# Modulation rows of a decoder layer: gathered and transposed on chip, written to DRAM by one transfer

## The diff under test

The four vectors are gathered as 32 neighbouring columns of `der` (the third is now copied there), TensorE transposes them to 32 rows of 128 numbers in a free part of bank 7, VectorE copies the rows to SBUF, and one transfer writes 32 rows of 512 bytes. The vectors are made after the first block whose last group comes after group 157 (block 18, before: 21); the copy of the rows follows block 19; the transpose stands in TensorE's order after the fourth group of block 19.

```diff
-        der = sbt(st, "der", 32, F32)
+        der = sbt(st, "der", 40, F32)
...
+                MROW = sbt(ph, "MROW", 128, F32)
...
+                        last_group.append(len(groups) - 1)
+
+                MOD_BLOCK = next(b for b in range(len(blocks)) if last_group[b] > 157)
+                MOD_ROWS_GROUP = last_group[MOD_BLOCK] + 4
...
-                    sp.wait_ge(s_der2, 4)
-                    for v, (src, c0) in enumerate([(der, 8), (der, 16), (modT, 24), (der, 24)]):
-                        sp.dma_start(out=bass.AP(d_bc, v * 1024, [[1, 128], [128, 8]]), in_=src[:, c0:c0 + 8],
-                                     allow_slow_non_contiguous=True).then_inc(s_bcw, 16)
+                    sp.wait_ge(s_mrow, 1)
+                    sp.dma_start(out=bass.AP(d_bc, 0, [[128, 32], [1, 128]]), in_=MROW[0:32, 0:128]).then_inc(s_bcw, 16)
+                    sp.wait_ge(s_bcw, 16)
...
                         pe_pv(g)
                         if mod_due(g):
                             pe_mod(16 + g // 5, 7)
+                        if g == MOD_ROWS_GROUP:
+                            pe_mod_rows()
...
-                    dve.tensor_tensor(der[:, 24:32], modT[:, 40:48], smalls[:, C_GOF:C_GOF + 8], ALU.mult).then_inc(s_der2, 1)
+                    dve.tensor_copy(der[:, 24:32], modT[:, 24:32]).then_inc(s_der2, 1)
+                    dve.tensor_tensor(der[:, 32:40], modT[:, 40:48], smalls[:, C_GOF:C_GOF + 8], ALU.mult).then_inc(s_der2, 1)
+
+                def dve_mrow():
+                    dve.wait_ge(s_modrow, 1)
+                    dve.tensor_copy(MROW[0:32, 0:128], PS[7][0:32, 128:256]).then_inc(s_mrow, 1)
+
+                def pe_mod_rows():
+                    pe.wait_ge(s_der2, 5)
+                    pe.matmul(PS[7][0:32, 128:256], der[:, 8:40], ident_f, is_transpose=True).then_inc(s_modrow, 1)
...
-                        if b == 21:
+                        if b == MOD_BLOCK:
                             dve_der2()
+                        if b == MOD_BLOCK + 1:
+                            dve_mrow()
...
-                    sp.wait_ge(s_bcw, 64)
+                    sp.wait_ge(s_bcw, 16)
```

More of the change, by code:

```diff
@@ L203, in build_nc @@
                 s_gcum = sem("pe_gate_sums")
+                s_modrow = sem("pe_mod_rows")
+                s_mrow = sem("dve_mod_rows")
                 s_s = sem("pe_scores")
@@ L209, in build_nc @@
                 G_CS, G_END = 20, 24
-                groups, blocks = [], []
+                groups, blocks, last_group = [], [], []
                 for h in range(8):
```

## The computation

```python
mod = silu(c) @ w_ada + b_ada
sh1, sc1, gt1, sh2, sc2, gt2 = split(mod, 6)
h = rmsnorm(x, g_pre_mix) * (1 + sc1) + sh1
z = h @ w_in
fox_o = forgetting_attention(z)          # 8 heads, causal, 2048 positions
mlstm_o = gated_mlstm(z)                 # 4 heads
x = x + gt1 * rmsnorm(concat(fox_o, mlstm_o) @ w_out, g_post_mix)
h = rmsnorm(x, g_pre_ffn) * (1 + sc2) + sh2
ua, ub = split(causal_dwconv(h @ w_up), 2)
x = x + gt2 * rmsnorm((silu(ua) * ub) @ w_down, g_post_ffn)
```

## Where the time went without the edit

| what | before |
|---|---|
| time, median of 3 runs (range) | 1052.14 us (1051.38 to 1054.82) |
| profiled execution, slowest of 8 cores (span) | 1050.4 us |
| spans of the cores | 1044.7 to 1050.4 us |
| TensorE / VectorE / ScalarE busy, whole span | 88% / 64% / 50% |
| reciprocal of a block (L607) | 32 of 3,355 ns |
| DMA packets under 512 bytes, whole span | 7,840 of 40,269 |
| DMA packets under 512 bytes, from 225 to 345 us | 4,321 of 5,721 |
| instruction packets (two queues), from 225 to 345 us | 10 |

### Profiler output for the unedited kernel

The page is one execution under the profiler, slowest core; times in us unless marked ns, Lnnn a source line. Parts: engine busy times, 40 slices in busy tenths (PEclk is TensorE's granted clock), DMA queues, the critical chain, the costliest instruction groups (busy, mean ns, idle before and its releaser), DMA issues.

```text
span 1050.4 us, 15846 instructions; the slowest of 8 cores (1044.7 to 1050.4 us)
## 1 busy us (share of the span) xinstructions
PE 923.5 (88%) x5237; PEld 444.0 (42%) x5237; DVE 671.4 (64%) x740; ACT 526.6 (50%) x849; POOL 298.0 (28%) x283
## 2 busy tenths in 40 slices
PE   0659998999679877975897799999999999999997
PEld 0224444554234353443343344444444444444443
DVE  6445637999676676868588477777777777222222
ACT  1135448999564554546599454444544545111111
POOL 5010011210002471475155244555433343100000
PEclk9789999999899988989899799999999999999999
DMA  9984018883603400213677144544322220242331
GB/s 179 182 216 87 2 15 132 112 122 41 1 9 57 106 2 11 31 25 58 202 224 240 28 79 81 81 80 72 60 41 41 41 40 4 87 152 100 120 121 61
DMA packets 40269, 87.75 MB, mean 84 GB/s; under 512 B 7840, under 2 KB 8096, under 8 KB 39936
## 3 DMA queue, kind: packets, MB, share of 16 engines
q0 software_dynamic: 21456, 41.59, 25.8%
q1 hardware_dynamic: 18736, 45.15, 14.8%
HBM read 111.12 MB, written 16.79 MB: 122 GB/s over the span
## 4 chain that ended last, share of the span: by engine, by line
PE 67%; DVE 12%; DMA 6%; ACT 6%; issue 5%; POOL 2%; SPq 1%; another core or an unknown queue 1%; DVEq 0%; ACTq 0%; POOLq 0%
PE ps L1304 29%; PE ps L1380 14%; DVE sb_BCE L607 6%; PE ps L797 6%; PE ps L331 3%; DMA sb_wa<-wada 3%; PE ps L409 3%; PE ps L424 2%; PE ps L809 2%; PE ps L339 2%; DMA sb_OT<-xT 2%; DVE sb_Ym L1089 1%; ACT sb_jkC L1218 1%; PE ps L1207 1%; ACT sb_jkC L1226 1%
## 5 line engine op out<-in xcount | busy, mean ns | idle before, releaser
L1304 PE MATMUL ps<-sb_BIGA,sb_AR 128*128 128x512 bf16 x1408 | 305.8, 380 | 0.0
L1337 DVE SCALAR_TENSOR_TENSOR sb_AR<-ps,sb_smalls,sb_AR 128x1024 f32<-128x1024 f32 (+2 forms) x176 | 225.6, 1283 | 87.8 <-ACT sb_AR L1313 77.6
L1304 PEld LDWEIGHTS ps<-sb_BIGA,sb_AR 128*128 128x128 bf16 x1408 | 138.2, 98 | 167.2 <-issue 2.2
L1313 ACT ACTIVATE sb_AR<-ps,sb_smalls 128x1024 f32<-128x1024 f32 x88 | 106.0, 1205 | 158.9 <-PE ps L1304 158.9
L1380 PE MATMUL ps<-sb_wd,sb_G 128*128 128x512 bf16 x704 | 152.1, 379 | 0.0
L488 ACT ACTIVATE sb_ptf<-ps 128x512 bf16<-128x512 f32 (+1 forms) x288 | 136.7, 712 | 17.7 <-PE ps L409 9.2
L607 DVE RECIPROCAL sb_BCE<-ps 64x512 f32<-64x512 f32 x32 | 107.4, 3355 | 33.7 <-DMA sb_KZ<-sb_BCE 18.0
L1291 POOL TENSOR_TENSOR sb_G<-sb_AR 128x2048 bf16<-128x2048 f32 x22 | 99.7, 4530 | 71.8 <-DVE sb_AR L1337 71.8
L409 PE MATMUL ps<-sb_AR,sb_KZ 128*128 128x512 bf16 (+1 forms) x320 | 109.0, 352 | 11.9 <-ACT sb_ptf L488 10.9
L424 PE MATMUL ps<-sb_ptf,sb_VA 128*128 128x512 bf16 (+1 forms) x320 | 107.5, 353 | 3.4 <-DVE sb_OT L609 3.2
L1380 PEld LDWEIGHTS ps<-sb_wd,sb_G 128*128 128x128 bf16 x704 | 68.9, 98 | 83.1
(11 more groups left out here) (169 smaller groups left out, 1110.7 us busy)
## 6 DMA issues: line engine op xcount, KB each, us to landing
sb_AR<-wup POOLq DMA_DIRECT2D x44, 256.0 KB, 3.8
sb_wa<-wada POOLq DMA_DIRECT2D x36, 256.0 KB, 4.9
sb_OT<-xT SPq DMA_DIRECT2D x4, 2048.0 KB, 17.8
sb_xtC<-x SPq DMA_DIRECT2D x16, 512.0 KB, 5.7
x1s<-sb_x1C SPq DMA_DIRECT2D x16, 512.0 KB, 6.2
sb_BIGA<-x1s SPq DMA_DIRECT2D x16, 512.0 KB, 4.1
out<-sb_BIGA SPq DMA_DIRECT2D x16, 512.0 KB, 2.9
sb_FW<-wfm POOLq DMA_DIRECT2D x24, 256.0 KB, 6.4
```

Of the source, the lines that this page charges most:

```text
L1304: ii = pe.matmul(PS[4 * (w % 2) + blk], W[w % 4][:, kc * 128:(kc + 1) * 128], hblk(kc, blk), start=(kc == 0), stop=(kc == 7))
L1313: act.activation(ACC[w % 3][:, hf * 1024:(hf + 1) * 1024], PSALL[:, o + hf * 1024: o + (hf + 1) * 1024], AF.Identity, bias=smalls[:, C_FCB ...
L1337: dve.scalar_tensor_tensor(ACC[w % 3][:, lo:hi], PSALL[:, o + lo - sh: o + hi - sh], smalls[:, C_FCW + ch * 3 + tap: C_FCW + ch * 3 + tap ...
```

## Measured

New time over old: 0.9939, so faster.

| | before | after |
|---|---|---|
| time, median | 1052.14 us | 1046.31 us (4 runs, 1046.04 to 1047.13) |
| ratio, 95% interval | 1 | 0.9939 (0.9924 to 0.9954) |
| profiled execution, slowest core (span) | 1050.4 us | 1044.5 us |
| DMA packets under 512 bytes, whole span | 7,840 | 3,696 |

What follows compares the result with a forecast made beforehand. The prediction took VectorE, ScalarE and TensorE as all nearly full in the attention stage, with ScalarE's idle pieces on the path ending it. Sum: 1052.1 - 10.9 + 5 = 1046.2, say 1046.5 us, between 1040 and 1052.

Steps and rivals of the forecast that it cites:

- both terms of the sum: Attention stage: 10.9 us gained from removing the small writes, 5 us charged for TensorE's added wait.
- The main cause of the gain: Attention stage: removing four writes of 1,024 single 4-byte elements, issued near 258 us, was to save 10.9 us.
- four idle pieces of ScalarE: Attention stage, after the writes' issue: 1.74 + 4.31 + 2.37 + 2.44 = 10.9 us, on the path that ends the stage.
- the piece of 2.44 us at 292 us: ScalarE's last counted idle piece, counted in the 10.9 us; comes when the writes are over and may stay.
- instruction fetches queue behind the small packets: Attention stage: fetches share the DMA engines with the small writes; TensorE nearly stops, 0.64 us of work in four.
- The new wait of TensorE: After block 19's fourth group, TensorE waits for derived rows from near 240 us, about 6 us; charged 5 us.
- four prepared groups: At TensorE's new wait in the attention stage: groups already prepared hide 2 of about 6 us from ScalarE.
- The clock behind the wait: At TensorE's new wait: a dip of the clock is included in the 5 us charged.
- The rival: Attention stage: stalls come from ordinary instruction fetches and stay, the new wait adds, about 1057 us; slower by over 0.3%: 0.09.
- Later stages: The stages after attention keep their length, so they add nothing to the sum.

## Afterwards

### Why the prediction was right, and where it was not

The time was forecast as 1046.5 us and measured as 1046.31 us. The direction and the main cause were right, but both terms of the sum were too small, and the errors cancelled: the closeness is partly luck.

- **The main cause of the gain: the 4,096 writes of 4 bytes.** With them alone replaced by wide writes the kernel before took 1040.44 us, a ratio of 0.9862 to the kernel before beside it, or 14.5 us less (12.5 to 16.5); with them put back into the changed kernel it took 1064.15 us, 15.6 us more than without. The prediction credited 10.9 us, from four idle pieces of ScalarE. This term was mis-sized. It left out three more pieces of the same stretch (0.17, 0.55 and 1.44 us, 13.0 us together on that core), and it thought that the piece of 2.44 us at 292 us might stay, since the small packets were over by then. It went too.

- **How the writes do harm.** The prediction took it that instruction fetches queue behind the small packets and so stop TensorE, with ScalarE waiting for it. One instruction packet did take 10.9 us behind them, and 0.9 us elsewhere. But this step is not borne out. In the kernel before, no instruction packet is listed from 256 to 274 us, on the slowest core, and two of ScalarE's idle pieces, 1.74 and 4.31 us, had ended by then. ScalarE went on at 273.40 us and TensorE behind it, at 274.14 us, so ScalarE's scores had, by TensorE's rows, been multiplied before the stop. With the four writes put back into the changed kernel, most idle pieces lay between 265 and 284 us, without an instruction packet. With a quarter of the writes, on one core, an idle piece of 3.28 us ended at 273.24 us, and from 270 to 276 us no packet of any kind started. ScalarE waited for a release that the profile doesn't name; where it was held up stays open, and for the later pieces slow fetches are not excluded. One thing is shown: unfinished writes outlast their packets. When the four writes were put back into the changed kernel, they had landed 37.2 us after the first was issued, more than 8 us after the last of their packets.

- **The new wait of TensorE.** It was forecast to begin near 240 us and to last about 6 us, until a transpose near 246 us; it lasted 6.22 us, and the transpose began at 245.91 us. Its price was forecast as 5 us and is 7.9 us, give or take 3: with the transpose two blocks later the kernel took 1040.51 us, a ratio of 0.9864, against 0.9939 for the change as made. The step that failed is that four prepared groups would hide 2 us of it. ScalarE ran dry at 227.93 + 12.86 = 240.79 us, 1.1 us after TensorE's last product ended; but its next exponential began at 246.81 us, 0.9 us after the transpose. So ScalarE stood 6.01 of the 6.22 us, and only 0.2 us were hidden.

- **The clock behind the wait.** The granted clock, the share of its full clock that TensorE is given, fell while TensorE stood: it was 1.00 from 240 to 244 us and 0.57 and 0.58 in the next two stretches of 4 us, a mixture of full speed and half speed (2.4 and 1.2 GHz). Exponentials then followed each other at 248.52 - 247.66 = 0.86 us instead of 0.49. The six small idle pieces of this time are 0.26 x 4 + 0.36 + 0.20 = 1.6 us, where the prediction's sum left about 1 us for the clock. With the 6.01 us they make 7.6 us, close to the 7.9 us that the run without the wait gave back.

- **The rival.** That the gaps were ordinary instruction fetches and would stay, with 1057 us, is refuted: with wide writes at the same place in the order no gap is left.

- **Later stages.** They were forecast to keep their length and took 736.1 us instead of 737.5 us on the slowest cores.

That 1052.1 - 14.5 + 7.9 = 1045.5 us is near the measured time proves little, as the 7.9 us were worked out from the measured change. The traces say the same on their own: on the slowest cores ScalarE's idle pieces went from 13.0 to 7.6 us, and the attention stage ended 4.5 us earlier. The change keeps less than half of what its write brings, because its transpose stands in TensorE's order before its data is there.

### What to carry to other kernels

Look for stores whose pieces are a few bytes, even where nothing waits for their data: here 16 KB, off the path of data, cost 14.5 us in a stage whose engines were nearly full. In the profile of this kernel it looked like idle pieces that end by "remote", with the DMA busy and hardly a byte moved; with a quarter of the writes the DMA was no longer busy, and the pieces were there still. A small operation that is put into the order of a nearly full engine should stand where its inputs have long been ready; two blocks later here was worth 7.9 us, give or take 3.

### What the runs showed of the hardware that was not expected

- The cost in time did not go by the number of small writes: 1,024 of them cost 7.6 us, 4,096 cost 14.5 us. It differs from core to core: with 1,024 of them ScalarE's idle pieces were 2.5 to 8.1 us, with 4,096 they were 10.4 to 13.0 us, and the slowest core sets the time.
- Put back into the changed kernel, the four transfers of 4 KB had landed 37.2 us after the first was issued, and the issue of one of them took 8.5 us; for 16 KB in rows of 512 bytes SyncE waited 1.1 us.
- Small pieces are not all alike. The Trainium skill, "DMA: Bandwidth & Descriptors", section "Specifications", puts the smallest piece for full rate at 512 bytes, with a read-modify-write below it. In the run with wide writes, 256 pieces of 96 and 32 bytes left no gap in ScalarE's timeline; 1,024 and 4,096 pieces of 4 bytes did leave gaps. These runs don't tell whether the size or the number of the pieces decides.
